# Expert weight matrices loaded and copied in two parts of 2 MB in place of four parts of 1 MB

### What does this kernel compute?

```python
logits = xt @ w_router + b_router
top_vals, top_idx = lax.top_k(logits, TOP_K)          # TOP_K = 4, N_EXPERTS = 32
gates = jax.nn.softmax(top_vals, axis=-1)
...
def expert_block(args):                               # rows of one expert
    xb, e = args
    gt = jnp.minimum(xb @ w_gate[e] + b_gate[e], 7.0)
    up = jnp.clip(xb @ w_up[e] + b_up[e], -7.0, 7.0)
    hid = gt * jax.nn.sigmoid(1.702 * gt) * (up + 1.0)
    return hid @ w_down[e] + b_down[e]
...
out = jnp.zeros((T + 1, D)).at[row_tok].add(y_rows * row_gate[:, None])[:T]
```

### What was edited?

Every matrix is now split in two parts in place of four. A load is 2 MB, the semaphores for landed, used and copied parts are two to a matrix, TensorE waits twice in a product, and ScalarE copies the gate matrix in two pieces of 128 x 4096 in place of four of 128 x 2048. The bytes, the matmuls and their order are unchanged.

```diff
 class Experts:
     MATS = 3
-    PARTS = 4
+    PARTS = 2
```

### Where does the old version spend its time?

One profiled execution on the slowest core, in us unless ns is written; L12 is line 12 of the kernel. 1 busy time (PEld: TensorE's weight loads), 2 busy tenths in 40 slices (PEclk: granted clock), 3 DMA queues, 4 the chain that ended last, 5 costly groups with the idle time before them and its releaser, 6 DMA issues. The chain is left out here.

```text
span 2558.8 us, 26604 instructions
## 1 busy us (share of the span) xinstructions
PE 2342.1 (92%) x9515; PEld 1030.6 (40%) x9516; DVE 641.2 (25%) x1358; ACT 652.7 (26%) x834; POOL 306.8 (12%) x301
## 2 busy tenths in 40 slices
PE   6999999889899999989897899999999999999980
PEld 4445665534344444435445433333333333333320
DVE  1311666631100000132424212111111121211116
ACT  1211222220000000000210344444343444434430
POOL 1002111002110101020121100000000000000006
PEclk7999999889899999989996799999999999999995
DMA  8354322210720222131004769999999999999974
GB/s 315 117 198 114 84 65 92 91 50 0 294 79 33 99 82 82 49 116 68 1 11 194 277 256 407 393 410 410 410 410 409 406 406 410 405 405 400 405 286 180
DMA packets 189010, 570.70 MB, mean 223 GB/s; under 512 B 12279, under 2 KB 47276, under 8 KB 186892
## 3 DMA queue, kind: packets, MB, share of 16 engines
q1 hardware_dynamic: 172832, 528.15, 53.7%
q0 software_dynamic: 6432, 21.66, 2.3%
q10 hardware_dynamic: 9676, 19.99, 2.0%
HBM read 545.57 MB, written 24.18 MB: 223 GB/s over the span
## 5 line engine op out<-in xcount | busy, mean ns | idle before, releaser
L2016 ACT COPY expert_ring<-expert_ring 128x2048 f32 x180 | 333.2, 1896 | 102.5 <-DMA expert_ring<-in_w_gate_dram 91.4
L2076 PE MATMUL banks<-expert_ring,slot_xT_gate 128*64 128x512 f32 x1440 | 332.6, 604 | 1.5 <-ACT slot_xT_gate L1981 0.7
L2076 PE MATMUL banks<-expert_ring,slot_xT_up 128*64 128x512 f32 x1440 | 320.5, 596 | 5.4 <-DMA expert_ring<-in_w_up_dram 5.4
L2076 PE MATMUL banks<-expert_ring,hiddenT 128*64 128x512 f32 x1440 | 318.4, 595 | 2.1 <-DVE hiddenT L2147 2.1
L1172 PE MATMUL banks<-hT,weight_ring 128*128 128x512 f32 x512 | 223.5, 597 | 6.8 <-PEq L2273 4.6
L1190 PE MATMUL banks<-weight_ring,hidden_T 128*128 128x512 f32 x512 | 220.7, 593 | 1.5 <-PE banks L1172 1.1
L2076 PEld LDWEIGHTS banks<-expert_ring,hiddenT 128*64 128x64 f32 x1440 | 103.6, 138 | 208.7 <-issue 206.4
L2076 PEld LDWEIGHTS banks<-expert_ring,slot_xT_gate 128*64 128x64 f32 x1440 | 100.9, 139 | 193.9 <-issue 191.7
L2076 PEld LDWEIGHTS banks<-expert_ring,slot_xT_up 128*64 128x64 f32 x1440 | 98.8, 137 | 195.0 <-issue 182.1
L1172 PEld LDWEIGHTS banks<-hT,weight_ring 128*128 128x128 f32 x512 | 97.3, 191 | 132.5 <-issue 132.5
L1190 PEld LDWEIGHTS banks<-weight_ring,hidden_T 128*128 128x128 f32 x512 | 97.0, 190 | 125.3 <-issue 125.3
(11 more groups left out here) (403 smaller groups left out, 2250.2 us busy)
## 6 DMA issues: line engine op xcount, KB each, us to landing
expert_ring<-in_w_gate_dram SPq DMA_DIRECT2D x128, 1024.0 KB, 15.8
expert_ring<-in_w_up_dram SPq DMA_DIRECT2D x128, 1024.0 KB, 14.4
expert_ring<-in_w_down_dram SPq DMA_DIRECT2D x128, 1024.0 KB, 13.1
weight_ring<-in_w_ada_dram SPq DMA_DIRECT2D x12, 2048.0 KB, 11.2
weight_ring<-in_w_in_dram SPq DMA_DIRECT2D x8, 2048.0 KB, 14.8
weight_ring<-in_w_ff_in_dram SPq DMA_DIRECT2D x8, 2048.0 KB, 8.6
weight_ring<-in_w_ff_out_dram SPq DMA_DIRECT2D x8, 2048.0 KB, 7.7
weight_ring<-in_w_in_dram SPq DMA_DIRECT2D x24, 512.0 KB, 6.7
```

The source lines that it names most:

```text
L2016: nc.scalar.copy(flat_ring[:, c * size:(c + 1) * size], flat_ring[:, bass.ds(source + c * size, size)])\
L2076: x = nc.tensor.matmul(ps[h * CAP:(h + 1) * CAP, bank, :], lhs[:, k % 4, (k // 4) * CAP:(k // 4 + 1) * CAP], X.ring[:, m, k, h * HALF:(h + ...
```

### How fast was the old version?

| | |
|---|---|
| time, median of 3 runs | 2561.92 us (2557.57 to 2562.97) |
| profiled execution: its own time | 2560.56 us |
| profiled execution: span | 2558.8 us |
| mean granted TensorE clock | 0.948 |
| TensorE matmul busy | 2342.1 us (92%) |
| ScalarE busy | 652.7 us (26%) |
| ScalarE's copies of the gate parts | x180, 333.2 us, mean 1896 ns |
| gate, up and down part loads | x128 each, 1024 KB, medians 15.8, 14.4 and 13.1 us from issue to landing |

### Faster or slower?

The edit cost 0.69% of the run time.

The changed kernel took 2578.86 us (median of 4 runs, 2577.1 to 2579.38) against 2561.41 us (4 runs, 2557.57 to 2562.97) for the kernel before: ratio 1.0069, 95% interval 1.0052 to 1.0087, so 17.4 us slower; the interval leaves out 1. The profiled execution took 2577.1 us, with a span of 2575.3 us in place of 2558.8 us.

A forecast was written before the change was run, and what follows sets the result against it. The prediction took the loads to bound the expert stage and added 1.9 us for the last copy, 1.9 us for the late start and 1.8 us for one thin place: +5.6 on 2561.9, so 2567.5 us, range 2561 to 2576.

The forecast's parts named there:

- the late start: At the expert stage's start, gate loads wait for a longer first copy, so the saturated stretch starts 1.9 us later.
- the last copy: After the last landed gate piece, about 2320 us, a copy twice as long makes TensorE resume about 1.9 us later.
- the thin place: At the stage's start, following up or down loads also leave by halves: an estimated 1.8 us, the size of one copy.
- the loads bound the stage: In the expert stage, about 1440 to 2486 us, loads bound the time, at some 410 GB/s from about 1560 us.
- a 2 MB load as such moves no slower: In the saturated stretch bytes, packets and matmuls stay the same, so its pace should not change; no cost.
- fewer issues and waits give nothing back: Over the path, fewer waits and issues were to gain nothing.
- the queue is deep: In the saturated stretch loads landed 13.0 to 21.6 us after issue, so a release one piece later is mostly absorbed.
- The way to end at 2562 us: Strongest way to end not slower: the deep queue hides late start and longer last copy; chance of the same 0.43.
- The wait of 3.79 us: At the gate copies, TensorE's wait for ScalarE, from which it resumes after the copy of the last landed piece.

### Why was the prediction wrong?

The main cause of the measured 17.4 us is that the queue of loads runs dry at the turn of the gate matrix. In the fourth place of the ring a gate part must land, be copied by ScalarE and only then be refilled, and SyncE, which issues in order, stands at that refill with the up and down loads of the next expert behind it. With two parts the copy lasts 3.61 us and only one part, which takes 5.1 us to transfer, is in flight behind the landed one. About 1.2 us until the landing is seen and 1.9 us from the issue until the refill moves come on top of the copy (read from the half microseconds around 2036 us), so the turnaround is an estimated 6.9 us and does not fit. At 2036 us the DMA engines fell to 86 GB/s for 2 us. Ten such breaks beside one that was there before raised the transfer time lost (each stretch of 2 us between 1560 and 2440 us counted against 410 GB/s) from 7.5 to 26.1 us. With the gate alone in four parts again the kernel took 2560.26 us, as before (ratio 1.0001), and with the gate alone in two parts 2577.05 us.

Point by point:

- The prediction forecast 5.6 us, slower, with 2576 us as the upper end; the kernel took 2578.86 us. The direction was right in part by luck: of its three terms, the late start was hardly there (0.3 us), the last copy acted by another path, and the thin place stood for ten.
- It said that the loads bound the stage. Right: the span grew by 16.5 us while the rate between 1560 and 2460 us fell from 406 to 397 GB/s, and with the gate copied in four pieces behind 2 MB loads TensorE waited 11.8 us in place of 19.4 for the gate copies, with no gain in time (2577.86 us).
- It said that a 2 MB load as such moves no slower and that fewer issues and waits give nothing back. Right in steady flow: with only the up and down loads at 2 MB the time was that of before (2560.26 us). An issue took 0.373 us for either size.
- It said that the queue is deep, 13.0 to 21.6 us from issue to landing, so that a release one piece later is absorbed and the saturated stretch keeps its pace. This is the step that failed. The depth was read from one window, 1955 to 2012 us, whose gate copies (1978 to 1988 us) have up and down loads between them and the next gate loads. Within 2026 to 2044 us the kernel before shows a shortest landing of 8.6 us and, from 2030 us, a rate of 350 GB/s for 4 us. The queue is shallow twice in a round of five experts, where SyncE issues two gate matrices in a row: there the only work left in it is the gate matrix whose landing the next issue waits for. The way to end at 2562 us that the prediction named, a deep queue that hides both delays, rests on the same reading. What delays the issue at such a place delays every load after it.
- It put the cost of the longer copy at 1.9 us, paid once by TensorE after the last such place, near 2320 us, as TensorE is full from there on. The length of the copy was nearly right (3.61 us in place of 1.90, so 1.7 us more), the path wrong: it was paid on the side of the loads, and at each of ten turns, two of them after 2320 us. TensorE did not stay full either: between 2320 and 2360 us it was busy for 33.32 of 40 us, before for 39.86. The wait of 3.79 us that the prediction read for this step was one for the copy of the up product, which ScalarE does behind the gate copies. Shortening the copies to 1.9 us, with 2 MB loads kept and the second half of each part left uncopied, brought the kernel to 2559.27 us, ratio 1.0007 (0.9996 to 1.0018).
- It added 1.9 us for a later start of the saturated stretch. After the start of the first copy the first refill did come later (3.8 in place of 2.1 us), but ScalarE began that copy 1.4 us earlier in this execution, the refills were issued at 1533.75 us against 1533.47 and the next up loads at 1539.73 us against 1539.45, so next to nothing was carried into the stage.
- It allowed 1.8 us for one thin place. There were ten, at about that size each on average: 17.4 / 10 = 1.7 us. The sum was short by the count of the places, not by the size of one. That the size fits is in part luck: the reason given, up and down loads that leave by halves, cost nothing when it was tried alone (2560.26 us).
- What stays open: with 1 MB loads but the same two long copies, the loss was 12.4 us, not 17. In that kernel the rate was back at 412 GB/s in the 2 us after the break near 2036 us, with 2 MB loads at 328. The runs don't tell what delays the recovery.

The Trainium skill, page "DMA: Bandwidth & Descriptors", section "Anatomy of one DMA — SWDGE (gpsimd) path", gives one DMA that GpSimd issues a fixed cost of about 2.0 us, most of it in confirming that the last byte has landed. The loads here are issued by SyncE; in their trace the second part was seen landed 1.2 us after the rate fell, which agrees in kind, but no run here measures this cost by itself. The Trainium skill has on the same page, in its section "Bandwidth", the rule to batch to at least 1 MiB. Both kernels meet it, and the trace shows 410 GB/s between breaks with either size.

### What carries over to other kernels?

Where a buffer's refill waits for its own landing and a copy out of it, the part's size is a term of the loop: the time until the landing is seen, the copy of one part, the issue and the time until the refill moves must fit into the transfer of the other parts that are queued behind it. Four parts left three parts (7.7 us) in flight against a 1.9 us copy, two parts left one (5.1 us) against 3.6 us, and the kernel took 0.7% more time. Choose the number of parts by matrix: the up and down matrices took 2 MB loads at no cost and no gain, and only the gate needed four. The depth of a queue is to be read at its thinnest place, here where the issue rows show eight gate loads in a row, by the rate in stretches of 2 us around each refill that waits for a copy, and a cost found there is multiplied by the number of such places.

### What did the runs show of the hardware?

After the break near 2036 us the DMA rate did not jump back with 2 MB loads: 86 and 328 GB/s in two stretches of 2 us, then 376 over 4 us. With two 1 MB loads in their place it was 178, then 412.

A queue that ran dry took longer to move again than the issue itself: at that turn an issue took 0.37 us, but the rate was back only 1.9 us after the issue began, and the part before was seen landed 1.2 us after the rate had fallen.

A stage in which TensorE was busy for 40.00 of 40 us lost time on the side of the loads all the same (377 in place of 410 GB/s between 1920 and 1960 us). The loss showed on TensorE in other stretches, such as 2320 to 2360 us; over the 900 us its busy time fell from 878.40 to 865.79 us. No run here follows one break to the wait that it caused.
